# The prompts' attention keys by heads, stored transposed, in place of by tiles with transposes on TensorE

## What was changed

The prompts' keys are computed by heads: the item `dp` is now `fm` with the 128 weight columns of a head stationary and the 512 prompt tokens moving. Its eviction writes the head's row of `dkT` directly, and the f32 copy for the output beside it; the transposes (`tk`), their evictions and the buffers `dkb` are gone. The output `ndk` is then stored as heads x features x tokens and put in order on the host. `ostage` keeps its address.

```diff
@@ work_order
     for h in range(4):
         main.append([("dk", h), ] + pend + [("rx", "k", h, 0), ("rx", "k", h, 1)])
         pend = []
-        main.append([("dp", h), ("rr", "k", h, 0), ("rr", "k", h, 1)] + ([("tk", h - 1)] if h else []))
-    main.append([("tk", 3)])
+        main.append([("dp", h), ("rr", "k", h, 0), ("rr", "k", h, 1)])
@@ pe
-                elif k in ("gv", "dp", "dv", "G"):
-                    c0 = {"gv": 512, "dp": 1568, "dv": 2080}.get(k) or 2592 + it[1] * 512
+                elif k in ("gv", "dv", "G"):
+                    c0 = {"gv": 512, "dv": 2080}.get(k) or 2592 + it[1] * 512
...
-                elif k in ("dq", "dk"):
+                elif k in ("dq", "dk", "dp"):
...
-                    fm(it, wb, it[1] * 128, OWN if k == "dq" else SAMPLE)
+                    fm(it, wb, it[1] * 128, {"dq": OWN, "dk": SAMPLE, "dp": PROMPTS}[k])
...
-                elif k == "tk":
-                    P.wait_ge(*EV[("dp", it[1])])
-                    for h in range(4):
-                        ins = mm(psb(it)[:, h * 128:(h + 1) * 128], dkb[it[1] % 2][:, h * 128:(h + 1) * 128], ident, True, True)
-                    ins.then_inc(MM[it][0], 1)
...
                 elif k == "qk":
                     _, ci, h, p = it
                     if ci < 2:
-                        P.wait_ge(*EV[("tk", 2 * ci)])
-                        P.wait_ge(*EV[("tk", 2 * ci + 1)])
+                        P.wait_ge(*EV[("dp", h)])
@@ act
                     if k == "dp":
-                        if T >= 2:
-                            A.wait_ge(*MM[("tk", T - 2)])
-                        ins = a.copy(out=dkb[T % 2], in_=ps)
+
+                        A.wait_ge(sem("hD"), 15)
+                        ins = a.copy(out=dkT[:, T, 0:512], in_=ps)
...
-                elif k == "tk" and mine:
-                    T = it[1]
-
-                    A.wait_ge(sem("hD"), 15)
-                    a.copy(out=dkT[:, :, T * 128:(T + 1) * 128], in_=psb(it).rearrange("p (h t) -> p h t", h=4)).then_inc(EV[it][0], 1)
@@ dve
-                    if T >= 2:
-                        V.wait_ge(*MM[("tk", T - 2)])
-                    v.tensor_copy(out=dkb[T % 2], in_=ps)
+                    V.wait_ge(sem("hA"), 9)
+                    v.tensor_copy(out=dkT[:, T, 0:512], in_=ps)
...
-                elif k == "tk" and mine:
-                    T = it[1]
-                    V.wait_ge(sem("hA"), 9)
-                    v.tensor_copy(out=dkT[:, :, T * 128:(T + 1) * 128], in_=psb(it).rearrange("p (h t) -> p h t", h=4)).then_inc(EV[it][0], 1)
@@ host
-        ndk[2 * j:2 * j + 2, 0] = np.asarray(res["ndk"]).reshape(2, 256, 4, 2, 64)
+        ndk[2 * j:2 * j + 2, 0] = np.asarray(res["ndk"]).reshape(4, 128, 512).transpose(2, 0, 1).reshape(2, 256, 4, 2, 64)
```

More of the change, by code:

```diff
@@ L178, in evacuator @@
         return "A"
-    if k in ("ab", "gv", "gq", "tr", "tk", "dp"):
+    if k in ("ab", "gv", "gq", "tr", "dp"):
         return "A" if it[1] % 2 else "D"
     return "D"
-NBANKS = {"st": 1, "mr": 1, "md": 1, "gq": 1, "ab": 1, "tr": 1, "lr": 1, "gv": 1, "dq": 2, "rr": 1, "gb": 1, "dk": 2, "dp": 1, "tk": 1,
+NBANKS = {"st": 1, "mr": 1, "md": 1, "gq": 1, "ab": 1, "tr": 1, "lr": 1, "gv": 1, "dq": 2, "rr": 1, "gb": 1, "dk": 2, "dp": 1,
           "dv": 1, "G": 1, "gz": 1, "gw": 1, "gc": 1, "gd": 1, "od": 1, "gA": 2, "oA": 2, "ga": 2, "go": 2, "ot": 1, "qk": 2, "av": 2, "op": 2}
@@ L422, in build_program @@
         rt2 = [t.take([128, 512], F32) for _ in range(2)]
-        dkb = [t.take([128, 512], BF16) for _ in range(2)]
+        t = again(z7, 22 * 1024)
         ostage = [t.take([128, 512], F32) for _ in range(2)]
@@ L454, in build_program @@
         SAMPLE = [(512, 512), (1024, 512)]
+        PROMPTS = [(0, 512)]
         xT_v = xT_d.rearrange("k p t -> p k t")
@@ L485, in gla_buffers_free @@
             e.wait_ge(*MM[last("rr")])
-            e.wait_ge(*MM[last("tk")])
         def first_weights_done(e):
```

## The computation

```python
p = jnp.einsum('bld,dp->blp', h, w_in_l)
gq, gk, gv, lr_f, lr_b, dq, dk, dv, gate = jnp.split(p, idx, axis=-1)
dk = dk.reshape(bsz, n, DIFF_HEADS, 2, DIFF_DH)          # 4 heads x 2 x 64 = 512 columns
# prompts
o_diff = diff_attention(dq, dk, dv, lam)                 # softmax(q k^T) per head, twice, differenced
new_k.append(dk)                                         # output new_diff_k
# samples
dk = apply_axial_rope(dk, rope_tables)
k_all = jnp.concatenate([cache_diff_k[:, l], dk], axis=1)
```

## The kernel as it stood

| | before |
|---|---|
| time, median of 3 runs | 324.5 us (323.59 to 325.02) |
| the profiled execution's own time | 325.67 us |
| span of its slowest core | 324.5 us (cores: 313.8 to 324.5) |
| TensorE (PE) matmul busy | 230.7 us, 71% |
| TensorE weight load (PEld) busy | 117.5 us, 36% |
| VectorE (DVE) busy | 165.0 us, 51% |
| ScalarE (ACT) busy | 133.0 us, 41% |
| GpSimd (POOL) busy | 86.9 us, 27% |
| chain that ended last, by engine | PE 49%, DMA 16%, DVE 13%, issue 9%, ACT 6%, POOL 5% |

### Profiler output for the unedited kernel

How to read it: one execution, slowest core, us unless ns; L and a number is a source line. 1 busy time by engine, 2 the same in 40 slices (tenths; PEclk the granted TensorE clock), 3 DMA queues, 4 the chain that set the end, 5 groups by cost and what they waited for, 6 DMA issues and landing times.

```text
span 324.5 us, 4982 instructions; the slowest of 8 cores (313.8 to 324.5 us)
## 1 busy us (share of the span) xinstructions
PE 230.7 (71%) x1629; PEld 117.5 (36%) x1629; DVE 165.0 (51%) x280; ACT 133.0 (41%) x217; POOL 86.9 (27%) x110
## 2 busy tenths in 40 slices
PE   0024112249997999998895999998988989589830
PEld 0002110016643545453343444444434444344410
DVE  0000512294419523474398857746786166755764
ACT  0124004322273126544383317263743764951511
POOL 8400000000000011233349554271554130421213
PEclk9999999999999899999798679999999599969985
DMA  8899999999900008540054019190952932401313
GB/s 71 157 252 169 142 218 229 226 181 221 166 15 0 2 2 130 72 91 34 33 114 83 34 20 202 39 161 15 218 97 37 161 63 70 191 3 63 134 66 129
DMA packets 27550, 35.00 MB, mean 108 GB/s; under 512 B 4671, under 2 KB 20994, under 8 KB 27524
## 3 DMA queue, kind: packets, MB, share of 16 engines
q0 software_dynamic: 19744, 17.33, 38.4%
q1 hardware_dynamic: 7780, 17.34, 17.6%
HBM read 46.22 MB, written 5.77 MB: 160 GB/s over the span
## 4 chain that ended last, share of the span: by engine, by line
PE 49%; DMA 16%; DVE 13%; issue 9%; ACT 6%; POOL 5%; DVEq 1%; ACTq 0%; POOLq 0%; SPq 0%
PE psb L511 47%; DMA arena<-wmod 10%; DMA arena<-xT 6%; PE psb L759 2%; DVE arena L967 1%; POOL arena L1314 1%; DVE arena L989 1%; DVE arena L1121 1%; DVE arena L1218 1%; POOL arena L1291 1%; DVE arena L1234 1%; DVE arena L1239 1%; DVE arena L1244 1%; DVE arena L1172 1%; ACT arena L950 1%
## 5 line engine op out<-in xcount | busy, mean ns | idle before, releaser
L511 PE MATMUL psb<-arena 128*128 128x512 bf16 (+8 forms) x1373 | 213.8, 315 | 77.3 <-ACT arena L798 37.4
L511 PEld LDWEIGHTS psb<-arena 128*128 128x128 bf16 (+3 forms) x1373 | 102.0, 103 | 182.3 <-issue 115.5
L967 DVE TENSOR_TENSOR arena<-arena 128x2048 f32<-128x2048 f32 x6 | 13.5, 2289 | 49.4 <-ACT arena L808 49.4
L941 ACT ACTIVATE arena<-psb 128x1024 bf16<-128x1024 f32 x32 | 32.2, 1032 | 14.1 <-PE psb L511 14.1
L1257 POOL DMA_DIRECT2D arena<-win x6 | 5.4, 910 | 113.6 <-PE psb L511 113.6
L759 PE MATMUL psb<-arena 128*128 128x129 bf16 x256 | 21.6, 232 | 4.6 <-ACT arena L941 2.7
L1284 POOL TENSOR_TENSOR arena<-arena 128x512 bf16<-128x512 f32 (+1 forms) x12 | 13.7, 1158 | 26.1 <-DVE arena L1076 26.1
L759 PEld LDWEIGHTS psb<-arena 128*128 128x128 bf16 x256 | 16.0, 103 | 12.3 <-issue 12.3
L1304 POOL TENSOR_TENSOR arena<-arena 128x512 f32<-128x512 f32 x12 | 16.1, 1349 | 15.2 <-DVE arena L1095 15.2
L798 ACT ACTIVATE arena<-arena 128x2048 bf16<-128x2048 f32 x6 | 11.3, 1908 | 16.7 <-DMA arena<-xT 16.7
L862 ACT CAST arena<-psb 128x512 bf16<-128x512 f32 x12 | 7.2, 597 | 23.0 <-PE psb L511 23.0
(11 more groups left out here) (105 smaller groups left out, 221.4 us busy)
## 6 DMA issues: line engine op xcount, KB each, us to landing
arena<-win POOLq DMA_DIRECT2D x7, 1024.0 KB, 55.7
arena<-wmod POOLq DMA_DIRECT2D x6, 1024.0 KB, 24.2
arena<-xT SPq DMA_DIRECT2D x6, 1024.0 KB, 17.0
arena<-xtm SPq DMA_DIRECT2D x6, 512.0 KB, 3.5
arena<-wout POOLq DMA_DIRECT2D x2, 1024.0 KB, 13.8
yp<-arena SPq DMA_DIRECT2D x4, 512.0 KB, 3.0
ndk<-arena SPq DMA_DIRECT2D x4, 256.0 KB, 2.4
ndv<-arena SPq DMA_DIRECT2D x4, 256.0 KB, 3.3
```

The costliest lines, as they stand in the source:

```text
L511: return nc.tensor.matmul(out, lhsT=lhsT, rhs=rhs, start=start, stop=stop)
L941: a.activation(out=E[n % 4], in_=psb2(it), func=AF.Exp, scale=SCALE_ATT).then_inc(EV[it][0], 1)
L967: v.tensor_tensor(out=x_, in0=x_, in1=rstd[b % 2].unsqueeze(1).to_broadcast([128, 4, 512]), op=ALU.mult).then_inc(sem("xn"), 1)
```

## Timing with the edit

Faster: a run takes 1.5% less time than it did.

The kernel after took 321.75 us (median of 7 runs, 317.78 to 322.69), the kernel before, timed beside it, 325.35 us (median of 7, 323.59 to 326.86). The ratio is 0.9851, 95% interval 0.9812 to 0.9891. On 325.35 us this is 4.8 us faster (3.5 to 6.1). One of the seven executions after, that of 322.69 us, fell into the chip's slower state and is left out of the ratio; the two medians above lie 3.6 us apart, inside the same interval.

What follows compares the result with a forecast made beforehand. It took TensorE as the bound from 128 to 164 us: 2.5 us of idle hops plus 0.9 us of transposes made 3.4 us, at most 4.1 with evictions; 2.3 us counted, giving 322.2 us, range 319.8 to 324.8.

Steps and rivals of the forecast that it cites:

- The waits of 0.38 and 1.72 us are the transposes' hop: At 146.67 and 155.36 us TensorE waits for two psum copies before transposing; with 0.44 at 164.13, 2.5 us idle removed.
- Sixteen transposes cost 0.9 us of TensorE: The 16 removed 128x128 transposes, each a quarter of a 512-column matmul's 0.23 us, save TensorE 0.9 us.
- The evictions give at most 0.7 us on top: Ahead of gate and decay work, part of VectorE's 0.68 us for deleted evictions may add, for at most 4.1 us.
- The decay work spread over one step fewer costs something: Side work (decays) spreads over one step fewer; named among reasons not to expect all the gain, without its own size.
- A denser TensorE may be granted less clock: TensorE with less idle may get less clock; it had 0.86 from 152 to 164 us, 0.78 from 177 to 200.
- Two thirds of the sum of 3.4 us reach the end: Of 3.4 us, 2.3 us reaches the end; after 177 us no transfer of fixed time catches the chain.
- New waits of ScalarE and VectorE on TensorE could make it slower, 326.5 us: New order of banks and side work adds waits and the clock falls further: 326.5 us; slower by over 0.5%, chance 0.10.

## Afterwards

### Why the prediction was right in its direction and wrong in its reasons

The prediction said 322.2 us with a range of 319.8 to 324.8, and faster; 321.75 us were measured. Against the kernel before it forecast 2.3 us, and 4.8 us came (3.5 to 6.1). That the time came out so near is partly luck: the reason given for most of the sum was not the true one, and several terms were missed that happened to help.

In what follows the stage is the stretch from the first copy of the queries into `dqT` to the first tanh of the gates. On cores whose clock stayed full it took 46.6 us before and 41.8 us after.

The main cause is a psum bank. Before the change, the samples' keys of heads 2 and 3 were handed a bank that the prompts' keys just ahead of them had filled, and TensorE stood 0.38 and 1.72 us for its eviction. Deleting the transposes from the list of work changed the hand-out of banks, so that these keys no longer meet a fresh bank. With the transposes all kept and nothing changed but the banks, the stage fell from 46.6 to 44.3 us and the whole by 1.48% (0.9 to 2.0), as much as by the full change (1.49%). With the old clash put back into the changed kernel the waits came back (0.61 and 1.12 us) though no transpose was left. On the slowest core, where the clock also fell to half behind the wait of 1.72 us, the stage went from 48.3 to 41.8 us, 6.4 us less by the unrounded times, and the banks alone give 4.0 of it.

Point by point:

- *The waits of 0.38 and 1.72 us are the transposes' hop*, that is, TensorE waits for the two copies ahead of a transpose. This is the step that failed. The sizes were read rightly and they did vanish, but they belonged to the matmuls that came next, the 512-column ones of the samples' keys, waiting for a bank. Only the third, 0.44 us, stood ahead of the transposes; it stayed when only the banks were changed. The releaser named beside a wait says who ended it, not what for.
- *Sixteen transposes cost 0.9 us of TensorE.* The size was right, in part by luck: four more ahead of a wait took 0.22 or 0.23 us of it, 57 ns each. The forecast took 58 ns from a piece of 8.34 us that had run for 3.4 us at half clock; the same piece at full clock took 6.65 us, which would have given 46 ns. As a term of the sum it was wrong in the kernel before: doubling them all left the stage at 46.6 us: twelve of them stand ahead of the three waits, which took them up, and the stage's end did not hang on the last four. What they cost by themselves once those waits are gone was not run.
- *The evictions give at most 0.7 us on top.* Too small. VectorE's queue at the stage's end held ScalarE's last exponential back by 1.42 us, and the gates behind it. Moving the transposes' evictions off VectorE, with the banks kept, took 0.9 us from the stage (44.3 to 43.3 or 43.4).
- *The decay work spread over one step fewer costs something.* The wrong way round. The new order has one decay product less between the last of the samples' keys and the gates; the changed kernel in the old order took 42.8 us for the stage, against 41.8. Taken in one sequence, banks first, then the order, then the transposes with their evictions, the stage goes 46.6, 44.3, 43.5, 41.8: 2.3, 0.8 and 1.7 us, 4.8 in all. The parts depend on the sequence: the same order was worth 0.8 us with the transposes and 1.0 without them.
- *A denser TensorE may be granted less clock.* In this stage it was the opposite. The clock of 0.86 from 152 to 164 us, which the forecast named beside this, was a fall behind idle time. Behind the wait of 1.72 us, nine of sixteen cores of the kernel before (eight cores in each of two executions) fell to half clock and lost 1.7 us, the slowest core among them. After the change TensorE worked 34.62 us without a break, to the stage's end and past it, and no core's clock fell in the stage. With that wait shortened to 1.50 us by more transposes none of sixteen cores fell, and that kernel was 0.7% faster (0.3 to 1.0). The added transposes also changed TensorE's work ahead of the wait, so that its length alone decides is not shown. The Trainium skill, TensorE: Matmul & The Clock Gate, section "A second HAM failure mode: psum-queue depth-cycling", says of another kernel that cycled through psum banks that TensorE's short idle times between groups of matmuls came often enough for the clock to fall and rise again and again. Here a fall followed a single wait of 1.72 us on nine cores, and none followed the waits of 1.50, 1.12 and 0.61 us, so not every such gap does it.
- *Two thirds of the sum of 3.4 us reach the end.* For the slowest core the stage gave 6.4 us, and the whole gave 4.8 (3.5 to 6.1). How the rest of the kernel answers is not settled. The kernels whose stages took 41.8 to 44.3 us all came out at 0.980 to 0.985 of the time before, with intervals that overlap; with the old clash put back the stage was 1.9 us longer and the whole was not. The profiled executions show part of it, on the mean of the eight cores. From the stage's end to the end of the span they took 153.3 and 152.7 us before, 153.6 both with only the banks changed and after the full change, 152.1 with the old clash put back, and 154.8 with the old order. The time behind the stage so moves by a microsecond or so with the kernel, as much as the stages differ. The cores after the change also reached the stage 1.7 us later on the mean (119.8 against 118.1 us), ahead of all that was changed; no run says why. The clock also falls later on, at places that differ by core and kernel (the slowest core had 0.78 from 177 to 200 us before, and 0.79 from 173 to 196 us after).
- *New waits of ScalarE and VectorE on TensorE could make it slower, 326.5 us.* This did not come: TensorE's only wait of more than 0.2 us in the stage was one of 0.52 us, ahead of its unbroken piece.

### What to carry to other kernels

Where a wait stands in TensorE's timeline, look at the matmul that follows it before pricing what to remove: if it is not the consumer of the data that the releaser made, it may wait for a bank, and the list of which item held the bank last tells. Here a change of four lines in the hand-out shortened the whole by as much as the rewrite did (1.48 and 1.49%). When banks are handed out by age in a list, an item that takes two of them can be the one that meets a fresh one, as here; giving it a pair of its own cost nothing that the stage shows. The Trainium skill, Perfetto Trace Analysis, section "Matmuls", has the rule that independent groups should rotate through different banks so that evictions overlap the next group. This case agrees that a group which has to wait for an eviction pays for it (2.3 us of the stage), and adds that by rotation over all eight banks, as the kernel before did it, a pair can still come too early.

### What the runs showed of the hardware that was not expected

- Work added made the kernel faster: with 16 more transposes (0.9 us of TensorE) the whole took 0.9931 (0.9896 to 0.9967) of the time before, and 0 of 16 cores fell to the lower clock in the stage instead of 9 of 16. The idle time ahead of the place was 1.50 instead of 1.72 us.
- When it fell, the clock was at half for about 3.4 us, which cost 1.7 us, beginning 0.4 to 1.1 us after the wait had ended. Cores of one execution with the same waits to the hundredth of a microsecond differed in whether they fell.
- Each of four further 128x128 transposes in a row added 57 ns to TensorE's time, though the record of one is 219 ns long on the mean.
